# Two scan directions set to another distance, and the sums of squares of norms moved to VectorE

## The diff under test

In the scan, `streams` puts the directions at another distance. Counted in steps, the forward direction had taken 19 and the backward direction 6 when the even alternation began; now it is 10 and 6. In the steps of its first chunk of 64, the forward direction is then eight behind the backward one, where it was one ahead. The warm-up matmuls (on constants, whose result nothing reads) are 12 and 10 for the forward direction and 10 for the backward one, where they were 20 for the forward one.

In three of the four RMS norms of width 1024 (both convolution layers and the odd mixer) VectorE adds the eight squared tiles into one, and TensorE has one matmul, issued behind the first tile of the next product instead of ahead of it. ScalarE takes a one-column square root at the end of the stage before. The sums of the low-rank norms (three and two tiles) are added by VectorE as well. The shared part of the keys is copied by ScalarE instead of VectorE, in an earlier stage; the scale of the retention keys goes from a GpSimd instruction into the ScalarE copy that follows the transpose.

```diff
--- before.py
+++ after.py
@@ -1353,7 +1354,7 @@
         def fours(v, lv):
             return v.rearrange("q x (i b m) -> q x i b m", i=4, m=2 ** lv)
 
-        PREPARE, LEAD = 6, 7
+        PREPARE, LEAD = 6, 6
         VV, va1, gate = KK, HW, Rr
         oc, nw = columns(out_weights())
         ow = cut(Kr.rearrange("p a t -> p (a t)"), 0, nw)
@@ -1369,9 +1370,11 @@
             for _ in range(LEAD):
                 next(late, None)
                 next(runs[0])
-            for _ in range(PREPARE):
-                for g in (runs[0], runs[1], runs[0]):
-                    next(g)
+            next(runs[1])
+            for _ in range(PREPARE - 2):
+                next(runs[1])
+                next(runs[0])
+            next(runs[1])
             runs.append(bonus())
             while runs:
                 runs = [g for g in runs if next(g, "end") != "end"]
@@ -1401,9 +1404,10 @@
                                 *pe.on(name, n, hf, i))
                         yield
                 yield
+                if n == 0:
+                    warm_pe(w, e, "decays", 12)
                 yield
-                if n == 0:
-                    warm_pe(w, e, "prepared", 20)
+                warm_pe(w, e, ("prepared", n), 10)
                 w.wait_ge(dv["prepared", n, 1], IN_CON)
                 for ci, (c0, cn) in enumerate(d.chunks):
                     u = (n, ci)
@@ -2480,6 +2484,19 @@
                 e.scalar_tensor_tensor(out=self.x.l[:, k, :], in0=self.src[:, k, :], scalar=self.gain(k), in1=f32(self.x.h[:, k, :]), op0=MUL, op1=SUB).then_inc(
                     *dv.on("low", self.x.name, k))
 
+            def sum_dve(self, w, e, k):
+                w.wait_ge(ac[self.key, "square", k - 1], ac[self.key, "square", k], dv.now())
+                e.tensor_tensor(self.tmp[:, 0, :], self.tmp[:, 0, :], self.tmp[:, k, :], ADD).then_inc(*dv.on(self.key, "sum", k))
+
+            def root_table_act(self, w, e):
+                w.wait_ge(ac.now(), IN_CON)
+                e.activation(spare, con("o1024")[:, 0:1], ACT.Sqrt).then_inc(*ac.on())
+
+            def sum_pe(self, w, e):
+                b, free = psum.take((self.key, "var"))
+                w.wait_ge(*free, IN_CON, dv[self.key, "sum", 7])
+                e.matmul(PS[:, b, 0:T], con("o1024"), self.tmp[:, 0, :], start=True, stop=True).then_inc(*pe.on(self.key, "var"))
+
             def scale_act(self, w, e):
                 w.wait_ge(pe[self.key, "var"], IN_CON)
                 e.activation(self.scale, PS[:, psum[self.key, "var"], 0:T], ACT.Sqrt, bias=con("eps")[:, 1:2]).then_inc(*ac.on(self.key, "root"))
@@ -2581,9 +2598,8 @@
             w.wait_ge(*free, IN_CON)
             for a, (norm, n, mat) in enumerate(((n_q, 3, "o384"), (n_kv, 2, "o256"))):
                 for j in range(2):
-                    for k in range(n):
-                        w.wait_ge(ac[norm.key, "square", k])
-                        last = e.matmul(PS[:, b, 2 * a + j:2 * a + j + 1], norm.tmp[:, k, 128 * j:128 * j + 128], con(mat)[:, 0:1], start=k == 0, stop=k == n - 1)
+                    w.wait_ge(dv["low rank squares"])
+                    last = e.matmul(PS[:, b, 2 * a + j:2 * a + j + 1], norm.tmp[:, 0, 128 * j:128 * j + 128], con(mat)[:, 0:1], start=True, stop=True)
             last.then_inc(*pe.on("low rank"))
             for n in range(1, 4):
                 linear_tile_pe(w, e, "e_g", n, tiles["e_g"][n], x_even, T)
@@ -2716,6 +2732,10 @@
                 split_high(w, e, i)
                 if n == 3:
                     split_high(w, e, tiles["uq"][0])
+                if n == 1:
+                    w.wait_ge(dv["e_t", 0], ac["e_t", 0])
+                    for j in range(2):
+                        e.activation(KM[:, j, :, 64:96], bc(KRO[:, j, None, :], 8, 32), ACT.Copy).then_inc(*ac.on())
                 w.wait_ge(dv["gate in", n])
                 e.activation(TMP[:, n, :], RG[:, n, :], ACT.Sigmoid).then_inc(*ac.on("gate", n))
             w.wait_ge(pe["low rank"])
@@ -2749,14 +2769,14 @@
                     psum.gone["ukv", n, j] = [ac.now()]
                 if n == 0:
                     head_root("q")
-            w.wait_ge(ac.now(), dv["shared key"])
+            w.wait_ge(ac.now())
             for j in range(2):
                 e.activation(head_squares[j], KM[:, j], ACT.Square).then_inc(*ac.on("head squares", "k", j))
             head_root("k")
             for j in range(2):
                 for q in range(2):
                     w.wait_ge(pe["ret turned", j, q])
-                    e.activation(RF[:, 4 * q:4 * q + 4, 128 * j:128 * j + 128], PS[:, psum["ret turned", j, q], :].rearrange("p (h t) -> p h t", h=4), ACT.Copy).then_inc(
+                    e.activation(RF[:, 4 * q:4 * q + 4, 128 * j:128 * j + 128], PS[:, psum["ret turned", j, q], :].rearrange("p (h t) -> p h t", h=4), ACT.Copy, scale=64.0 ** -0.5 if q else 1.0).then_inc(
                         *ac.on("ret turned", j, q))
                     psum.gone["ret turned", j, q] = [ac.now()]
             for a, F in (("q", QF), ("k", KF)):
@@ -2821,6 +2841,7 @@
             for n, i in enumerate(tiles["e_o"]):
                 split_high(w, e, i)
                 n_conv[0].part_act(w, e, n, pe["after", "ukv"])
+            n_conv[0].root_table_act(w, e)
             ac.mark("even")
 
         def even_dve(w, e):
@@ -2871,6 +2892,11 @@
                 w.wait_ge(pe["e_t", n, 0])
                 e.tensor_scalar(KQV[:, 0, a:a + cw], PS[:, psum["e_t", n, 0], 0:cw], e_token[:, 0:1], None, MUL).then_inc(*dv.on("e_t", n))
                 psum.gone["e_t", n, 0] = [dv.now()]
+                if n == 1:
+                    for norm, k in ((n_q, 1), (n_kv, 1), (n_q, 2)):
+                        w.wait_ge(ac[norm.key, "square", 0], ac[norm.key, "square", k], dv.now())
+                        e.tensor_tensor(norm.tmp[:, 0, :], norm.tmp[:, 0, :], norm.tmp[:, k, :], ADD).then_inc(*dv.on())
+                    dv.mark("low rank squares")
                 for k in range(2):
                     y, u, d, l = (lgm[:, 4 * k + m, :] for m in range(4))
                     if n == 0:
@@ -2905,10 +2931,6 @@
             silu(3)
             dv.mark("gates silu")
             split_low(w, e, tiles["uq"][1])
-            w.wait_ge(dv.now(), ac["e_t", 0])
-            for j in range(2):
-                e.tensor_copy(KM[:, j, :, 64:96], bc(KRO[:, j, None, :], 8, 32)).then_inc(*dv.on())
-            dv.mark("shared key")
 
             def head_sums(a, j):
                 m = heads[a][2] + j
@@ -3007,6 +3029,9 @@
                 e.tensor_tensor(X2[:, n, :], X2[:, n, :], PS[:, psum["e_o", n], 0:T], ADD).then_inc(*dv.on("n_ffn0", "input", n))
                 psum.gone["e_o", n] = [dv.now()]
                 n_conv[0].part_dve(w, e, n)
+                if n > 1:
+                    n_conv[0].sum_dve(w, e, n - 1)
+            n_conv[0].sum_dve(w, e, 7)
             dv.mark("even")
 
         def even_pool(w, e):
@@ -3014,8 +3039,6 @@
             for half in range(2):
                 for j in range(2):
                     rope(w, e, po, rt2, RQK[:, j, 512 * half:512 * half + 512].rearrange("p (h c) -> p h c", h=8), 8, 32, j)
-            w.wait_ge(po.now())
-            e.tensor_scalar(RQK[:, :, 512:1024], RQK[:, :, 512:1024], 64.0 ** -0.5, None, MUL).then_inc(*po.on())
             po.mark("keys and queries")
             e.tensor_copy(head_rows[0:8], bc(con("ident")[0:8, 0:8, None], 8, 64)).then_inc(*po.on("head rows"))
             w.wait_ge(pe["mla score", 7])
@@ -3039,8 +3062,11 @@
             up, dn = f"cu{n_}", f"cd{n_}"
 
             def conv_pe(w, e):
-                rms_norm_pe(w, e, norm.key, norm.tmp, 8, T, "o1024")
-                linear_pe(w, e, up, norm.x, T)
+                for n, i in enumerate(tiles[up]):
+                    linear_tile_pe(w, e, up, n, i, norm.x, T)
+                    if n == 0:
+                        norm.sum_pe(w, e)
+                pe.mark("after", up)
                 linear_pe(w, e, dn, H, T)
                 pe.mark(stage)
 
@@ -3070,6 +3096,8 @@
                     split_high(w, e, i)
                     if n_ == 0:
                         n_odd.part_act(w, e, n, pe["after", "e_o"])
+                if n_ == 0:
+                    n_odd.root_table_act(w, e)
                 ac.mark(stage)
 
             def conv_dve(w, e):
@@ -3117,6 +3145,10 @@
                     e.tensor_tensor(X2[:, n, :], X2[:, n, :], ub[n % 2], ADD).then_inc(*dv.on(*(("n_odd", "input", n) if n_ == 0 else ())))
                     if n_ == 0:
                         n_odd.part_dve(w, e, n)
+                        if n > 1:
+                            n_odd.sum_dve(w, e, n - 1)
+                if n_ == 0:
+                    n_odd.sum_dve(w, e, 7)
                 dv.mark(stage)
 
             return conv_pe, conv_dve, conv_act
@@ -3162,7 +3194,6 @@
             return v.rearrange("p a (c t) -> p (a c) t", c=4)
 
         def odd_pe(w, e):
```

(13 more changed lines are left out.)

## The program it belongs to

```python
def _wkv7_step(S, inp):                      # scanned over L = 272 tokens, forward and backward
    r, w, k, v, kk, a = inp
    sa = jnp.einsum('bhvk,bhk->bhv', S, kk)
    S = S * w[:, :, None, :] - sa[..., None] * (kk * a)[:, :, None, :] + v[..., None] * k[:, :, None, :]
    y = jnp.einsum('bhvk,bhk->bhv', S, r)
    return S, y

def rwkv7_time_mix(x, ...):
    ...
    _, y_fwd = lax.scan(_wkv7_step, S0, (r_t, tm(decay[0]), tm(kd[0]), v_t, kk_t, tm(a[0])))
    _, y_bwd = lax.scan(_wkv7_step, S0, (r_t, tm(decay[1]), tm(kd[1]), v_t, kk_t, tm(a[1])), reverse=True)
    y = jnp.swapaxes(y_fwd + y_bwd, 0, 1)
    ...

def _rmsnorm(x, g):
    xf = x.astype(jnp.float32)
    y = xf * lax.rsqrt(jnp.mean(xf * xf, axis=-1, keepdims=True) + EPS)
    return (y * g.astype(jnp.float32)).astype(x.dtype)

def _mla(cq, ckv, k_rope, ...):              # low ranks 384 and 256, 8 heads
    q = (_rmsnorm(cq, q_norm) @ w_uq).reshape(B, S, H, MLA_QK)
    kv = (_rmsnorm(ckv, kv_norm) @ w_ukv).reshape(B, S, H, MLA_NOPE + MLA_V)
    k_nope, v = kv[..., :MLA_NOPE], kv[..., MLA_NOPE:]
    k = jnp.concatenate([k_nope, jnp.broadcast_to(k_rope[:, :, None, :], (B, S, H, MLA_ROPE))], axis=-1)
    ...

def _retention(rq, rk, rv, rg, ...):
    q = _rope(rq.reshape(B, S, H, RET_DK), positions)
    k = _rope(rk.reshape(B, S, H, RET_DK), positions) * (RET_DK ** -0.5)
    ...

def second_block(x, ...):                    # 256 tokens, 1024 wide
    for layer in range(DEPTH):
        i = layer // 2
        if layer % 2 == 0:
            h = _rmsnorm(x, mix_norm_even[i])
            cq, ckv, k_rope, rq, rk, rv, rg = _split(h @ w_in_even[i], EVEN_SPLIT)
            a = _mla(...)
            r = _retention(...)
            x = x + jnp.concatenate([a, r], axis=-1) @ w_out_even[i]
        else:
            h = _rmsnorm(x, mix_norm_odd[i])
            ...
            x = x + g @ w_out_odd[i]
        x = x + _conv_ffn(x, ffn_norm[layer], ...)   # begins with _rmsnorm(x, norm_g) @ w_up
    return x

def reference(x, meta, ...):
    x = first_block(x, meta, ...)            # attention, SwiGLU, the scan above, a mixture of experts
    return second_block(x, positions_2, ...)
```

## Baseline

| | |
|---|---|
| median of 3 runs | 2638.3 us (2636.04 to 2647.08) |
| profiled execution | 2632.07 us, span 2630.3 us |
| mean granted TensorE clock | 0.973 |
| TensorE busy | 2522.9 us (96% of the span) |
| VectorE busy | 1991.4 us (76%) |
| ScalarE busy | 1538.5 us (58%) |
| GpSimd busy | 52.5 us (2%) |
| chain that ended last | PE 88%, DVE 6%, ACT 3%, issue 1%, DMA 1% |

### Its profile

The page is one execution under the profiler, slowest core; times in us unless marked ns, Lnnn a source line. Parts: engine busy times, 40 slices in busy tenths (PEclk is TensorE's granted clock), DMA queues, the critical chain, the costliest instruction groups (busy, mean ns, idle before and its releaser), DMA issues.

```text
span 2630.3 us, 54618 instructions
## 1 busy us (share of the span) xinstructions
PE 2522.9 (96%) x23502; PEld 2344.5 (89%) x23502; DVE 1991.4 (76%) x3044; ACT 1538.5 (58%) x2505; POOL 52.5 (2%) x58
## 2 busy tenths in 40 slices
PE   8999999988989999999999999999998899999999
PEld 8779998867887899999999999999897799998999
DVE  4545547765544699999999999999877788575884
ACT  4435435444423577777777777777665565464663
POOL 0001100000000000000000000000003000000000
PEclk9889999978998999999999999999999999999999
DMA  6123452300002499999999999999832255451443
GB/s 245 71 73 120 167 188 103 112 1 3 20 4 90 164 362 343 359 347 363 340 368 335 372 336 368 338 373 336 312 132 102 81 193 180 174 186 55 169 179 127
DMA packets 83258, 538.48 MB, mean 205 GB/s; under 512 B 9488, under 2 KB 9616, under 8 KB 38976
## 3 DMA queue, kind: packets, MB, share of 16 engines
q1 hardware_dynamic: 82368, 530.68, 54.7%
q0 software_dynamic: 640, 4.22, 0.4%
HBM read 533.81 MB, written 1.05 MB: 203 GB/s over the span
## 4 chain that ended last, share of the span: by engine, by line
PE 88%; DVE 6%; ACT 3%; issue 1%; DMA 1%; DVEq 0%; SPq 0%; PEldq 0%; ACTq 0%
PE ps L575 24%; PE ps L576 23%; PE ps L577 23%; PE ps L1465 2%; PE ps L581 1%; PE ps L590 1%; DVE sl L533 1%; PE ps L1995 1%; PE ps L1400 1%; PE ps L1450 1%; PE ps L1459 1%; PE ps L818 1%; PE ps L1421 1%; PE ps L2140 1%; PE ps L1443 1%
## 5 line engine op out<-in xcount | busy, mean ns | idle before, releaser
L2222 DVE TENSOR_TENSOR sl<-ring,sh 128x1024 fp32r<-128x1024 f32 x613 | 718.2, 1220 | 13.7 <-ACT sh L2180 10.9
L2180 ACT ACTIVATE sh<-ring 128x1024 fp32r<-128x1024 f32 x613 | 608.9, 1061 | 1.3 <-DVE xl L2065 1.3
L575 PE MATMUL ps<-sh,xh 128*128 128x256 f32 (+2 forms) x2012 | 568.9, 283 | 2.1 <-DVE sl L533 1.2
L577 PE MATMUL ps<-sh,xl 128*128 128x256 f32 (+2 forms) x2012 | 568.3, 282 | 0.0
L576 PE MATMUL ps<-sl,xh 128*128 128x256 f32 (+2 forms) x2012 | 567.9, 282 | 0.0
L575 PE MATMUL ps<-xh,sh 128*128 128x256 f32 (+2 forms) x1856 | 537.0, 289 | 24.5 <-DVE sl L533 12.8
L576 PE MATMUL ps<-xl,sh 128*128 128x256 f32 (+2 forms) x1856 | 532.0, 287 | 0.0
L577 PE MATMUL ps<-xh,sl 128*128 128x256 f32 (+2 forms) x1856 | 528.8, 285 | 0.0
L533 DVE TENSOR_TENSOR sl<-ring,sh 128x1024 fp32r<-128x1024 f32 (+1 forms) x341 | 401.0, 1201 | 80.9 <-ACT sh L526 80.5
L526 ACT ACTIVATE sh<-ring 128x1024 fp32r<-128x1024 f32 (+1 forms) x341 | 338.9, 1021 | 112.1 <-PE ps L577 105.4
L575 PEld LDWEIGHTS ps<-sh,xh 128*128 128x128 f32 x2012 | 378.3, 188 | 11.8 <-DVE sl L533 1.5
(11 more groups left out here) (552 smaller groups left out, 3887.2 us busy)
## 6 DMA issues: line engine op xcount, KB each, us to landing
ring<-ws_d SPq DMA_DIRECT2D x229, 1024.0 KB, 7.1
ring<-ws_d SPq DMA_DIRECT2D x80, 1536.0 KB, 6.4
ring<-ws_d SPq DMA_DIRECT2D x225, 512.0 KB, 6.5
ring<-ws_d SPq DMA_DIRECT2D x24, 1408.0 KB, 6.0
ring<-ws_d SPq DMA_DIRECT2D x4, 1256.0 KB, 5.6
ring<-ws_d SPq DMA_DIRECT2D x2, 1088.0 KB, 4.8
scan_t<-scn_d POOLq DMA_DIRECT2D x1, 1844.0 KB, 7.7
ring<-ws_d SPq DMA_DIRECT2D x1, 1248.0 KB, 5.2
```

The lines of the kernel that those rows point to most:

```text
L575: e.matmul(out, ah, bh, start=start, stop=False)
L577: return e.matmul(out, al, bh, start=False, stop=stop)
L2180: e.activation(out, raw(u)[:, a:z], ACT.Copy).then_inc(*af.on("high", u, i))
L2222: e.tensor_tensor(l, raw(u)[:, a:z], f32(h), SUB).then_inc(s_fd if i < 2 else s_fp, 1)
```

## Forecast, written ahead of the run

The prediction took TensorE to bound the kernel, busy for 2522.9 of 2630.3 us. Norms 6.5 plus scan 7 made 13.5 us off 2638.3, so 2624.8 us, range 2612 to 2637.

## Timing with the edit

Run time went down by 1.2%.

The changed kernel takes 2606.6 us (median, 2600.96 to 2615.02) where the kernel before takes 2638.0; the ratio is 0.9884, 95% interval [0.9853, 0.9915], about 31 us or 1.2% faster.

The account below looks back on a forecast made before the run.

Parts of the forecast that it names:

- the norms: Three RMS norms of width 1024: 9.5 us of TensorE matmuls removed, 3 us taken back, 6.5 us net gain.
- the scan: Starting the backward direction eight steps earlier: 6 us of waits and 3 of clock, less 2 for warm-ups, net 7 us.
- The step that failed: Scan: the eight small forward steps fall in the full stretch and cost about what they save there.
- half of two waits for prepared keys: Scan, backward direction's preparation: half of TensorE's 8.1 and 4.0 us waits for VectorE goes, 6 us gained.
- The clock term: Scan, backward direction's preparation: the warm-up matmuls gain 3 us of clock.
- Their forecast cost of 2 us: Scan: warm-up matmuls that hide nothing cost 2 us.
- The count of the removed matmuls: Three 1024-wide norms: 7 matmuls of 0.45 us go each time, 3.2 us each, 9.5 us in all.
- The low-rank sums and the shared key: Low-rank norms and shared key: small VectorE work traded against each other, 0 us.
- The strongest way to end slower: Scan: microsecond TensorE waits at some twenty level steps cost 20 us against 6.5, about 2652 us; chance of slower 0.06.

## Looking back

### Why the prediction fell short of the gain

The prediction expected 13.5 us: 6.5 from the norms and 7 from the scan. The kernel became 31 us faster (0.9884 [0.9853, 0.9915]), below the lower end of the range. Its scan has a forward and a backward direction, each a chain of steps; after some steps at the front, one step of each is taken in turn. The keys' sums stand just ahead of the scan.

**The main cause is the place of nine forward scan steps.** Ahead of the backward direction's first product they cost 2.2 to 2.6 us each, and moved to the end of the scan they cost 1.2 us each. Before, 19 forward steps came ahead of the alternation and both directions ended together; now there are 10, and the forward direction runs on by itself for eight steps behind the backward direction's end.

- With nine steps taken from the front, the time from the keys' sums to the backward direction's first product fell from 91.6 to 69.8 us, in the changed kernel and with the scan part alone. With eight more put there in the kernel before, it rose to 109.4. With nine put back there, but after the backward direction's preparation as in the change, it rose from 69.8 to 92.8. That is 2.4, 2.2 and 2.6 us a step.
- Back at the end, the nine cost 11.0 us, 1.2 each: 16.0 from the backward direction's last product to the next stage instead of 5.0, in all three kernels with the new distance. (The steps aren't the same ones: at the front they are mostly those of the small first chunk of 16 tokens, at the end those of a chunk of 64. Where another order left 16 forward steps at the end, they cost 1.7 each.)
- The 67 steps of the backward direction between took 196.9 us before and 202.5 with only the norms changed, 193.3 after, 196.6 with the scan part alone and 192.6 with the nine steps put back: whether the forward direction was in phase or eight steps off made no difference outside that spread.
- Together, the scan went from 293.5 to 279.1 us, and took 282.5 and 283.3 in two more kernels with the new distance; in two more with the old distance it took 290.3 and 297.9. The scan part alone made the kernel 18 us faster (0.9931 [0.9906, 0.9956]), and with the distance put back the gain was gone (1.0010 [0.9986, 1.0034]).
- For level steps a good part of the difference in price is the clock. Those of a 64-token chunk (two steps a level), alone both times and with the same wait of 0.50 us for ScalarE, took 4.14 us a level at a granted clock of 0.50 at the front (eight steps added there) and 2.57 at 1.00 at the end (the forward direction ending 16 steps late). How the 2.4 us of a step of the small chunk divide into clock and waits isn't measured.

**The step that failed** is the price of the moved steps. The prediction said that the forward steps taken from the front "fall in the full stretch, where they cost about what they save", and so counted nothing for them. It took 38.61 busy of 40 us at clock 1.00, the best of the stretches, as the price of a step everywhere. It didn't price the other side: from 567 to 620 us the granted clock was 0.65 and TensorE was busy for 41.5 of 53 us, its steps waiting for VectorE and ScalarE. A step there costs 2.2 to 2.6 us, so moving it is worth the difference, 1.0 to 1.4 us a step. (It also counted eight steps; nine were moved.) In the place of a difference of prices the prediction summed half of two waits for prepared keys (8.1 and 4.0 us) and 3 us of clock, less 2 us for warm-up matmuls, and got 7 us where the traces show 10 to 14 and the timing of the scan part alone 18. The wait of 8.1 us was also read wrongly: it ends with the forward direction's own first product. And the gain doesn't need these waits to go: with the new distance and the old warm-up matmuls one of 7.2 us was still there, and the scan took 283.3 us.

**The clock term** of 3 us, a higher granted clock by more warm-up matmuls, didn't show. With the old ones and the new distance the kernel was as fast (0.9923 [0.9897, 0.9949] against 0.9931), and the scan took 283.3 us against 282.5. Their forecast cost of 2 us didn't show either; they fell in waits.

**The norms** came out near the forecast in sum, but by luck, from other parts. The second block, from its first norm on, went from 703.0 to 695.7 us, and without the scan part the kernel was 9 us faster (0.9967 [0.9941, 0.9992]), where 6.5 had been forecast.
- The three changed norms gave 3.2 us, not 6.5: 2.3 us over the first two, 0.95 in the last. The count of the removed matmuls, 9.5 us, stands, but they had hidden the tail of the last tile. Ahead of the first changed norm the product now waits 1.06 us for the last low part and the sum 0.37 us for the last add, and ahead of the 2.8-us tiles VectorE is the limit: its adds of 0.43 us push the last residual back. From the first residual to the last it took 20.3 us before (2071.91 to 2092.20) and 21.4 after (2046.23 to 2067.64). The prediction had 3 us for this over three norms; it was 6.3.
- The low-rank sums and the shared key, put at 0, gave 2.2 us: from the first norm to the first turn of the heads, 96.3 us before, 94.1 in the changed kernel and in the one without the scan part.
- The remaining 2.3 us lie in the gated mixer, where the granted clock from 2364 to 2390 us was 0.91 before and 1.00 in both kernels with the new norms. In kernels with the old norms, the stretch from the odd norm to the next one varied from 151.2 to 156.1 us, so these 2.3 us can't be put down to the change. From the turn of the heads to the even mixer's last product another 0.3 us was lost.

**What isn't the change's.** Of the 31.2 us between the two profiles, 6.4 lie ahead of the scan and 3.1 in the mixture of experts and its surroundings, in code that is the same. Over the eight profiles the first of these stretches ended at 515.9 to 522.5 us and the other took 1107.1 to 1111.3, with no relation to what was changed. The slower kernel with eight added forward steps had the short first stretch too (granted clock from 100 to 200 us 0.95, as in the changed kernel; 0.86 before). That leaves 21.7 us (14.4 + 7.3) for the change by the traces, against 27 by the sum of the two parts' timings (18 + 9) and 22 to 39 by the interval of the whole. The difference of 5 us between traces and timings stays open; the interval of the scan part's timing alone is 12 to 25 us.

**The strongest way to end slower** was to be new waits of a microsecond at twenty level steps. There are some (5.2 us for ScalarE's copies in the forward direction), but TensorE's idle time in the scan fell from 36.2 to 20.4 us, and to 30.7 with the old warm-up matmuls, which leave TensorE the same work as before.

### What to carry to other kernels

When work is moved from one stretch to another, price it at both ends: read what a step takes alone at the old place (clock, waits and all) and what it takes beside a partner at the new one, and take the difference, not the waits that seem to vanish. Where two dependent chains share in-order engines, keep few steps of one ahead of the other's start; here nine steps cost 22 us at the front and 11 us at the back, some of them there beside independent matmuls and all at full clock. A sum moved off the matrix engine also takes away what hid the last tile's chain: of 9.5 us of matmuls removed, 3.2 us of gain were left.

### What the runs showed of the hardware

Unchanged code isn't equally long in every execution: the attention and its neighbours, in eight profiles, took 515.9 to 522.5 us, with granted clocks of 0.86 to 0.95 in the same 100 us. At the front of the scan, where TensorE often waited (busy for 41.5 of 53 us), the granted clock was 0.65; in the full stretch (38.61 of 40 us) it was 1.00. At the lower of its two levels each small product takes 1.6 to 1.7 times as long: the middle product of a level has 0.67 us at full clock and 1.08 at the lower one, the last 1.11 and 1.91. The Trainium skill, "TensorE: Matmul & The Clock Gate", Part 1, names two states of 1.2 and 2.4 GHz. The granted clocks of 0.50 and 1.00 agree with that; the times of these small products grow by less than the factor of 2, and no run here shows why.
